# Inner layer norms of a two-layer decoder step: the order of VectorE's work on the first and third chunk, and the place of two TensorE reductions

**Trace summary.** How to read it: one execution, slowest core, us unless ns; L and a number is a source line. 1 busy time by engine, 2 the same in 40 slices (tenths; PEclk the granted TensorE clock), 3 DMA queues, 4 the chain that set the end, 5 groups by cost and what they waited for, 6 DMA issues and landing times.

```text
span 3070.3 us, 53053 instructions
## 1 busy us (share of the span) xinstructions
PE 2932.1 (95%) x20016; PEld 2765.1 (90%) x20016; DVE 1578.5 (51%) x2260; ACT 959.8 (31%) x1929; POOL 1281.8 (42%) x1036
## 2 busy tenths in 40 slices
PE   9999998999999999989999999997989999999997
PEld 8999988899999999988787877785879999999997
DVE  6656567832322212367777777778683232221224
ACT  3333321311001101126777777777131100100111
POOL 5222212143333333325767667675304334333334
PEclk9999999999999999999999999998999999999998
DMA  3111110244434434324454444444011111111111
GB/s 109 43 42 42 35 41 29 83 130 150 137 123 146 141 123 144 108 71 115 120 139 124 126 140 132 122 135 121 28 28 48 48 48 41 48 48 41 48 53 72
DMA packets 381283, 270.51 MB, mean 88 GB/s; under 512 B 12484, under 2 KB 376721, under 8 KB 379092
## 3 DMA queue, kind: packets, MB, share of 16 engines
q1 hardware_dynamic: 372052, 264.08, 28.5%
q10 hardware_dynamic: 9088, 4.52, 0.5%
HBM read 244.76 MB, written 82.51 MB: 107 GB/s over the span
## 4 chain that ended last, share of the span: by engine, by line
PE 83%; DVE 8%; ACT 4%; issue 2%; POOL 2%; DMA 1%; SPq 0%; DVEq 0%; ACTq 0%; POOLq 0%
PE bank L1847 62%; PE bank L2025 6%; PE bank L2099 2%; PE bank L2040 2%; PE bank L2119 2%; PE bank L1870 1%; POOL E L816 1%; PE bank L2089 1%; DVE L L1578 1%; DVE E L1568 1%; ACT E L1065 1%; ACT L L1075 1%; PE bank L2077 1%; PE bank L2132 1%; PE bank L2241 1%
## 5 line engine op out<-in xcount | busy, mean ns | idle before, releaser
L719 POOL TENSOR_TENSOR WH<-RAW,zero 128x1024 fp32r<-128x1024 f32 (+1 forms) x170 | 317.5, 1868 | 1447.5 <-PE bank L1847 1366.8
L1847 PE MATMUL bank<-XH,WH 128*128 128x352 f32 x2688 | 879.4, 327 | 13.1 <-DVE XL L1747 7.1
L1847 PE MATMUL bank<-XH,WL 128*128 128x352 f32 x2688 | 866.6, 322 | 0.0
L1847 PE MATMUL bank<-XL,WH 128*128 128x352 f32 x2688 | 866.5, 322 | 0.0
L1847 PEld LDWEIGHTS bank<-XH,WH 128*128 128x128 f32 x2688 | 508.6, 189 | 18.3 <-issue 14.0
L1847 PEld LDWEIGHTS bank<-XH,WL 128*128 128x128 f32 x2688 | 509.7, 190 | 0.5
L1847 PEld LDWEIGHTS bank<-XL,WH 128*128 128x128 f32 x2688 | 507.9, 189 | 0.0
L1847 PE MATMUL bank<-HH,WH 128*128 128x352 f32 x1344 | 436.8, 325 | 11.0 <-DVE R L1680 8.3
L1786 DVE TENSOR_TENSOR HF<-SG,bank 128x352 f32<-128x352 f32 x132 | 68.6, 521 | 721.3 <-PE bank L1847 713.3
L1847 PE MATMUL bank<-HH,WL 128*128 128x352 f32 x1344 | 434.5, 323 | 0.0
L1847 PE MATMUL bank<-HL,WH 128*128 128x352 f32 x1344 | 434.3, 323 | 0.0
(11 more groups left out here) (288 smaller groups left out, 4388.3 us busy)
## 6 DMA issues: line engine op xcount, KB each, us to landing
k_by_sample<-in_cache_k_dram SPq DMA_DIRECT2D x64, 512.0 KB, 5.0
v_by_sample<-in_cache_v_dram SPq DMA_DIRECT2D x64, 512.0 KB, 5.8
PK<-k_by_sample SPq DMA_DIRECT2D x128, 256.0 KB, 3.3
PV<-v_by_sample SPq DMA_DIRECT2D x128, 256.0 KB, 4.4
RAW<-in_ffn_w_gate_dram SPq DMA_DIRECT2D x44, 512.0 KB, 3.8
RAW<-in_ffn_w_up_dram SPq DMA_DIRECT2D x44, 512.0 KB, 3.8
RAW<-in_ffn_w_down_dram SPq DMA_DIRECT2D x32, 512.0 KB, 4.0
RAW<-in_ab_w_in_dram SPq DMA_DIRECT2D x24, 512.0 KB, 3.8
```

The source lines that it names most:

```text
L719: nc.gpsimd.tensor_tensor(WH[slot][:, 0:kb, :], RAW[slot][:, 0:kb, :], zero[:].to_broadcast([P, kb, P]), ALU.add).then_inc(w_split, 1)
L1847: last = t.matmul(to[:, 0:CW], w[slot][:, k, :], x[:, k, CH[c]], start=n == 0, stop=n == 3 * kb - 1)
```

**Timings so far.**

| | before |
|---|---|
| median of three runs | 3071.74 us |
| profiled execution, its own time | 3072.03 us |
| span in the trace | 3070.3 us |
| mean granted TensorE clock | 0.981 |
| TensorE matmul busy | 2932.1 us (95%) |
| VectorE busy | 1578.5 us (51%) |
| ScalarE busy | 959.8 us (31%) |
| GpSimd busy | 1281.8 us (42%) |

**Task.**

```python
def layer_norm(x, g, b):
    xf = x.astype(jnp.float32)
    mu = jnp.mean(xf, -1, keepdims=True)
    var = jnp.mean(jnp.square(xf - mu), -1, keepdims=True)
    return ((xf - mu) * lax.rsqrt(var + LN_EPS) * g + b).astype(x.dtype)

def swiglu(h, wg, wu, wd):
    return (jax.nn.silu(h @ wg) * (h @ wu)) @ wd

for layer in range(DEPTH):                  # DEPTH = 2; layer 0 gated mixer, layer 1 attention
    ...
    hp = layer_norm(DN_ALPHA * hp + mp, ln1_g[layer], ln1_b[layer])
    hs = layer_norm(DN_ALPHA * hs + ms, ln1_g[layer], ln1_b[layer])
    hp = layer_norm(DN_ALPHA * hp + swiglu(hp, ...), ln2_g[layer], ln2_b[layer])
    hs = layer_norm(DN_ALPHA * hs + swiglu(hs, ...), ln2_g[layer], ln2_b[layer])
```

**Modification.** In VectorE's list `weight_rest(0)` and all of `x_rest(0)` go ahead of `tail(5)`, the third chunk's last residual, and ahead of its centring. In TensorE's list `mean(n, 2)` goes from the end of the finished stage to behind the first product of the next stage, and `variance(n, 2)` from behind the first product to behind the second. Because the first product now writes bank 0 while `tail(5)` has not read its input, the last product of the finished stage goes to bank 1, with a wait for two more residuals.

```diff
-TAIL_BANK = (6, 7, 0)
+TAIL_BANK = (6, 7, 1)
...
                 centre(1, 1)
                 invert(0)
                 scale(0)
+                weight_rest(0)
+                x_rest(0)
                 tail(5)
-                weight_rest(0)
                 weight_rest(1)
                 centre(2, 0)
-                x_rest(0)
                 centre(2, 1)
                 for c in (1, 2):
                     invert(c)
...
                 for n in range(6):
                     first_product(n)
                     if n == 0:
+                        mean(1, 2)
+                    if n == 1:
                         variance(1, 2)
...
-                    pe.wait_ge(res1, before + (1 if (s, c) == (1, 2) else 0))
+                    pe.wait_ge(res1, before + (3 if (s, c) == (1, 2) else 0))
                     products(s, c, TAIL_BANK[c] if s else c)
                     if i == 2:
                         mean(n, 0)
...
                 variance(n, 0)
                 variance(n, 1)
-                mean(n, 2)
...
                             product(s, KD, c, XH, XL, 3 * s + c, normed(2 * l, c) if s == 0 else None)
                             if i == 0:
+                                mean(2 * l, 2)
+                            if i == 1:
                                 variance(2 * l, 2)
```

**Effect.** New time over old: 1.0022, so close to no change.

| | before | after |
|---|---|---|
| median | 3071.22 us (22 runs, 3064.42 to 3073.37) | 3077.80 us (22 runs, 3069.98 to 3083.10) |
| profiled execution, its own time | 3072.03 us | 3075.25 us |
| span in the trace | 3070.3 us | 3073.4 us |
| TensorE matmul busy | 2932.1 us | 2932.7 us |
| VectorE busy | 1578.5 us | 1570.6 us |

The changed kernel is slower: ratio 1.0022, 95% interval 1.0016 to 1.0028, or 6.6 us by the medians. The chain that ended last gives VectorE a larger share (part 4 of the page after, shares of the span by engine; VectorE had 8% before).

What follows compares the result with a forecast made beforehand. VectorE was taken to set the end at the inner norms. No gain at the second and third, perhaps 0.6 us at the first, against 0.9 us a norm, summed to -0.6 to +2.7 us: 3072.2 us, range 3069 to 3075.5 us.

Steps and rivals of the forecast that it cites:

- none at the second: Second norm, ahead of the attention: no gain, since ScalarE and VectorE carry the chain on to the attention.
- VectorE's list sets the end of the norm: Inner norms: VectorE, not TensorE, sets the end; work only reordered, so third norm's third remainders still begin at about 2295.7 us.
- those 4.2 us: Third norm: the next stage's first product starts about 4.2 us sooner, but this comes back before the third chunk.
- 0.6 us won at the first norm: First norm: TensorE came last by a little, 609.2 us against remainders from 607.87 us, so 0.6 us may be won.
- The clock: First product, if again as slow as 5.88 instead of 4.24 us, makes centring wait some 0.9 us at each norm.
- a slow first product that delays centring: At each norm: a slow first product makes the third mean late, and centring waits some 0.9 us.
- its way to slower: Third chunk's products: new waits halve the clock there too, costing 2.4 us at two norms; slower had 8%.
- the term of 2.4 us at each of two norms: Third chunk's products at two norms: clock halved by the new waits, 2.4 us lost at each.
- the forecast's slower case: 2.4 us at two norms for third-chunk products plus 0.9 us at three for centring: 7.5 us, 3079 us; slower 8%.
- its two ways: Third-chunk products at half clock, 2.4 us at two norms, and centring delayed by a slow first product, 0.9 us at three.

**Why the prediction was wrong.**

The forecast was 3072.2 us, between 3069 and 3075.5 us, most likely level; measured were 3077.80 us, 0.22% slower. In what follows the first, second and third norm are those ahead of layer 0's feed-forward, of the attention and of layer 1's feed-forward; the last residual is `tail(5)`, the remainders are `x_rest` and the mean is `mean(n, 2)`.

**The main cause of the outcome is a wait left in place at the second norm.** The attention's first product waits, ahead of everything, for all residuals of the stage before, the third chunk's last one included. Before, that residual came ahead of the first chunk's remainders, so the wait cost nothing beyond them. The change put it behind all eight remainders, so the product, whose first remainder is there at about 1365.65 us (0.51 us into the remainders that begin at 1365.14 us), starts at 1369.68 us, right behind the residual. The third chunk's mean now stands behind that product on TensorE, so it comes at 1375.33 us, and VectorE, which needs it to centre, stands idle for 4.64 us. Part of that is the clock, which fell 0.6 us into the product (matmuls of 0.32 us, then of 0.50 us from 1370.30 to 1373.53 us; granted clock 0.73 over 1369.60 to 1376.00 us): the product took 5.65 us, where a product of 24 matmuls at the full clock took 3.88; without that the gap would be about 2.9 us (an estimate, 4.64 less 1.77). The second norm is 5.96 us longer to the end of the first logits. With the wait asking for one residual fewer the gap is gone, the product's fall of the clock with it, and the stretch to the third chunk's remainders is back from 38.06 to 33.33 us (33.34 before); the ratio to the kernel before was 1.0009 (1.0000 to 1.0018) instead of 1.0022 (1.0016 to 1.0028). With the second norm put back to the old order it was 1.0007 (0.9998 to 1.0016), and that norm took 56.00 us, as before. With the change at the second norm alone, wait and all, the kernel took 3075.82 us against 3070.87.

Of the 5.96 us, 4.72 lie ahead of the third chunk's remainders. Another 0.67 us are lost by the first copy of the transposed keys (51.15 us behind the inversion, 45.76 before): the third chunk's products ran at a granted 0.64 in their first 4.7 us and held the chain there, while in the run with the altered wait, where they ran at 1.00, the copy came at 45.75 us. The last 0.57 us lie behind that copy, where the next product took 5.26 us (granted 0.75) instead of 4.56 (0.84).

**The step that failed: "none at the second" norm.** The forecast took all three norms to run by the same rule, VectorE's unbroken list, and gave each norm zero loss from its order. That held at the third norm, and at the first up to the third chunk's remainders. At the second, TensorE's list has one wait more than at the feed-forward norms, and the forecast, though the line was in the program, never asked which of TensorE's waits names work that the change moves later. An order that makes VectorE wait for TensorE (the mean behind a product) and TensorE for VectorE (the product behind a residual) turns an unbroken list into a round trip.

**VectorE's list sets the end of the norm: right.** The change removes no work there, and where VectorE meets no new wait its third remainders come at the same time: 33.90 us behind the first inversion before, 33.88 us (first norm) and 33.90 us (third norm) after. The first product did start as much sooner as forecast: 8.22 us behind the first inversion at the first norm (578.22 - 570.00) instead of 12.44 us (586.41 - 573.97). None of those 4.2 us reached the end, since TensorE waited 2.29 us for the third chunk's remainders, as forecast (2.3).

**0.6 us won at the first norm: the start was right, the end not.** The third chunk's first product started 34.51 us behind the first inversion instead of 35.24 us (three quarters of four products that took 15.28 us), 0.73 us sooner. But it took 5.72 us where a quarter of 15.28 us, 3.82 us, was needed before, and the norm became 1.17 us longer.

**The clock: rightly feared, put in the wrong place.** The forecast charged up to 0.9 us a norm for a slow first product that delays centring; at the first and third norm of the changed kernel VectorE had no gap at all, since that product ran at the full granted clock there (1.00). Where it was slow once more, 5.64 us at the third norm of the run with the altered wait and extra matmuls, the gap was 0.25 us. What it named as its way to slower, a lower clock for the third chunk's products after the new wait, did come at the first norm: granted clock 0.71 over the product, behind a wait of 2.29 us with the clock at 1.00. With the altered wait and four extra matmuls in that stretch the clock stayed at 1.00, the product took 4.16 us and the norm 0.30 us less than before. At the third norm the product kept the full clock (1.00, 4.23 us) without help. So the term of 2.4 us at each of two norms was 1.17 us at the first norm, 0.67 us at the second and nothing at the third. "TensorE: Matmul & The Clock Gate" of the Trainium skill, in Part 1 on the clock gate, has the array fall to half rate after idle time, and calls the number of slow matmuls variable from run to run. The fall behind 2.29 us of idle time at the first norm agrees with the first of these, though behind 2.26 us at the third norm the clock stayed at 1.00. The second shows in the first norm's `variance` matmuls, which with 2.32 us of idle time ahead took 6.69, 5.00 and 6.69 us in three profiles of the same order (granted clock 0.74, 1.00 and 0.74). The third chunk's product, by contrast, kept to its time in those three at each norm (5.67 to 5.72 us, and 4.23 to 4.24 us).

That the forecast's slower case, 7.5 us, lies near the measured 6.6 us is in part luck. Through its two ways, a slow third-chunk product and a slow first product that delays centring, came about 3.6 of the 7.1 us that the profiles add up to (1.17 and 0.67 us, and the estimated 1.77 us in the gap), not at the norms or in the sizes that it charged. Of the rest 0.57 us is the clock behind the key copy and 2.9 us the wait that it did not have; and with that wait altered the 1.77 and the 0.67 us went too.

**What stays open.** With the wait altered, the second norm was 1.41 us later at the logits, though its third remainders and the first copy of the transposed keys came on time. Behind that copy the granted clock was lower: 0.50 over the first key transposes, which took 1.13 us, against 0.98 and 0.67 us before; and 0.68 over the next product, which took 5.52 us, against 0.84 and 4.56 us. These differences, 0.46 and 0.96 us, make up the 1.41 us within rounding. TensorE waits 4 us ahead of those transposes in the kernel before as well; why the clock was lower there, and why it fell at the first norm and not at the third, was not tried. Nor was the mean put back ahead of the attention's product with the wait left in place. With wait and clock both mended the ratio is 0.9994 (0.9985 to 1.0003): no gain is shown.

**What to carry to other kernels.**

When work moves later in one engine's list, look for every wait on its counter in the other lists, those of the next stage above all: a counter that says "all done" was free as long as the moved item came early. A reduction put behind a product comes only when everything that the product waits for is there and the product has run: put it there only if that is early enough for the engine that needs the reduction. And where one engine's list is full from end to end, moving its items about lets others start sooner but not finish sooner; ask first what comes off that list.

**What the runs showed that was not expected.**

- Starts before the change's own code scatter more than the effect of most such changes: the first norm's first inversion lies between 568.77 and 575.15 us in six profiles, 6.4 us apart. Two spans say little here. Stretches measured from a shared event agree better: the third norm took 38.75 to 38.77 us in all five kernels without the extra matmuls, the first 39.06 and 39.17 us in the two kernels with the old order there.
- Behind a wait of about 2.3 us the first norm's third-chunk product took 5.67, 5.70 and 5.72 us in three profiles, and 4.16 us with TensorE kept busy through the wait; at the third norm the same order and wait gave 4.23, 4.24 and 4.23 us. Why the two places differ is open.
- Extra matmuls whose results nobody reads made the kernel no slower: with the altered wait it took 3073.09 us without them and 3068.81 us with them, on the same chip.
